# Expert outputs summed in memory by accumulating indirect DMAs, in place of a combine by gathers

## The chip, the cores and the metric

The kernel runs on one core of one Trainium2 chip. The metric is the device time of one execution in microseconds; the time before is the median of three runs.

## The reference

One layer of a decoder trunk over 1024 prompt rows and 64 sample rows of width 1024: token mixing, cross-attention, a mixture of experts, and a final norm. The part that the change touches:

```python
e_sel = jnp.einsum('tge,tg->te', e_logits, jax.nn.one_hot(g_idx, N_EXPERT_GROUPS, dtype=jnp.float32))
top_v, top_i = lax.top_k(e_sel, TOP_K_INNER)                       # 2 of 16 experts a row
top_w = jax.nn.softmax(top_v, axis=-1) * g_p
gates = jnp.sum(jax.nn.one_hot(expert_id, N_EXPERTS, dtype=jnp.float32) * top_w[..., None], axis=1)
hg = jnp.einsum('td,edf->tef', t, w_gate)
hu = jnp.einsum('td,edf->tef', t, w_up)
a = jax.nn.silu(hg) * hu * gates[..., None].astype(t.dtype)
y = jnp.einsum('tef,efd->td', a, w_down)
...
x = x + hierarchical_moe(rmsnorm(x, g_ffn), ...)
...
y_prompt = rmsnorm(yp, g_final)
y_sample = rmsnorm(ys, g_final)
```

## The kernel before

Rows are handled in 9 tiles of 128 (NT = 9, the last with the 64 sample rows). After the front stage and the attention the stream lies in SBUF as X (128 x 9 x 1024, float32). Three blocks follow, each of which starts when all engines have finished the one before.

**routing_block** norms X into xs, stores it to h_rows in memory, computes the router's logits, and sorts the 2 x 1088 pairs of row and expert by expert, each expert padded to whole tiles of 128. DVE works out the sort in a long chain of small steps; one-hot matrices big and A give, by 18 matrix products on TensorE (L1320), the table IDX: for each expert tile the 128 rows that it needs. POS holds the inverse: for each row, where its two results will lie in y_rows. WT holds the gates. TAB holds, for each tile, if an expert starts there and where its weights lie. How many tiles there are (17 to 32) is known on the chip alone; with this input there are 27.

**experts_block** runs one step per expert tile, written in tile_steps as 4 steps, a loop of 12, and a loop of 4 guarded steps each. All its products are split in three matmuls of 512 columns (split_product, L1459 to L1461), high and low parts of float32. Each engine has its own list of work, in order:

- POOL: fetch(j) gathers the 128 rows of tile j from h_rows into one of two buffers xg by an indirect DMA (L1540). It waits only for the turn of tile j-2, which frees the buffer.
- TensorE, step s: turn(s+1) turns xg of the next tile (8 transposes, L1650), gate_up(s) (24 matmuls), down(s-1) (12 matmuls), turn_a(s) (2 transposes, L1672).
- ACT, step s: copies the turned xT (L1564), takes the silu of gate_up(s) (L1576), copies aT after turn_a(s) (L1581), copies y of tile s-1 in two halves out of PSUM (L1588, L1590), and casts weight pieces (L1558) between these where an expert starts at tile s+2 or s+1. Then it issues the store of y to y_rows (L1594).
- DVE, step s: the low parts of all these, and silu times up (L1634).
- SP: loads the weights of experts ahead, three pieces of 1 MB each.

**combine_block** then gathers for each of the 9 tiles of the stream its rows of y_rows by POS, twice (L1734), adds them to X with the gates WT (L1764), norms (L1755, L1743, L1746, L1774) and stores.

Slots of padding gather row 0. In attention_stage SP also fills the part of y_rows from tile 17 on with 7.9 MB of x (L768), so that no unwritten memory is read.

Of the kernel before, what the change touches and what calls it, by code (L numbers as in the profile page):

```python
# [7 lines left out]
I32 = mybir.dt.int32  # L8
# [655 lines left out]
def attention_stage(nc, io, keep, base, x1_dram, kt_dram, vt_dram, y_dram):  # L664
# [34 lines left out]
    kv_ld, x_ld, fill_st = sem("kv_ld", 4), sem("x_ld", 3), sem("fill_st")  # L699
# [33 lines left out]
    def sp_program(sp):  # L733
# [409 lines left out]
def routing_buffers(nc, top, keep):  # L1143

    def sb(name, shape):
        nonlocal top
        top -= -(-int(np.prod(shape[1:])) * 4 // 64) * 64
        keep[name] = nc.alloc_sbuf_tensor_at("r_" + name, shape, F32, offset=top)
    sb("gffn", [P, D])
    sb("wr", [P, KC, NL2])  # L1150
    sb("brow", [1, NL2])
    sb("before", [P, P])
    sb("cst", [P, NCST])
    sb("tok", [P, 2, NT])
# [19 lines left out]
def routing_block(nc, io, keep, h_dram):  # L1174

    with ExitStack() as ctx:
# [3 lines left out]
        POS, WT, IDX, TAB = (keep[n] for n in ("pos", "wt", "idx", "tab"))  # L1180
# [4 lines left out]
        gffn, wr, brow, before, cst, tok, c_ld = (keep[n] for n in ("gffn", "wr", "brow", "before", "cst", "tok", "rc_ld"))  # L1185
# [18 lines left out]
        rk, bk, fl, rr, tt, pf = (sb(n, [P, K2]) for n in ("rk", "bk", "fl", "rr", "tt", "pf"))  # L1204
        cmp8 = sb("cmp8", [P, K2, NTHR - 1])
        A = sb("A", [P, K2, NTILE])
# [20 lines left out]
        def _(sp):  # L1227
            for p in range(3):
                load_piece(sp, io, keep, 0, p)
            for n in range(NT):  # L1230
                sp.wait_ge(xs_ok, n + 1)
                sp.dma_start(h_dram[n * P:(n + 1) * P, :], xs[:, n % XB, :]).then_inc(h_st[n % XB], 16)
                if n in (4, NT - 1):
                    for p in range(3):
                        sp.wait_ge(keep["w_ld"][p], 16 if n == 4 else 32)
                        load_piece(sp, io, keep, 1 if n == 4 else 2, p)
            for b in range(XB):
                sp.wait_ge(h_st[b], 16 * len(range(b, NT, XB)))
# [43 lines left out]
        def _(pe):  # L1282
# [36 lines left out]
            for i in range(K2):  # L1319
                last = pe.matmul(ps[:, 5, 0:NTILE], big[:, i, :], A[:, i, :], start=(i == 0), stop=(i == K2 - 1))  # L1320
# [3 lines left out]
        def _(dve):  # L1324
            dve.wait_ge(c_ld, 16 * keep["routing_loads"])
            for n in range(NT):
                dve.wait_ge(r_ok, 2 * SQ0 + 2 * n + 2)
                if n >= XB:
                    dve.wait_ge(tr_ps, SQ0 + n - XB + 1)
                    dve.wait_ge(h_st[n % XB], 16 * (n // XB))  # L1330
# [76 lines left out]
            for k in range(2):  # L1407
# [8 lines left out]
            dve.scalar_tensor_tensor(out=rr[:, :], in0=fl[:, :], scalar=-float(P), in1=rk[:, :], op0=ALU.mult, op1=ALU.add)  # L1416
            then(v(tt[:, :], bk[:, :], fl[:, :], ALU.add))
# [6 lines left out]
            then(v(A[:, :, :], bcast(tt[:, :], NTILE), itile[:, 0:NTILE].rearrange("p (o n) -> p o n", o=1).to_broadcast(  # L1424
                [P, K2, NTILE]), ALU.is_equal))
            for k in range(2):
                last = v(A[:, k * NT:(k + 1) * NT, :], A[:, k * NT:(k + 1) * NT, :], bcast(tok[:, 0, :], NTILE), ALU.mult)
# [20 lines left out]
            then(v(tef[:, :], end[:, NE - 1:NE].to_broadcast([P, NTAB]), later, ALU.is_gt))  # L1448
            then(r(used[:, 0:2], tef[:, :].rearrange("p (t o) -> p o t", o=2), AX_X, ALU.add))
            then(dve.tensor_scalar(TAB[:, 4, NE:NE + 2], used[:, 0:2], 16.0, None, ALU.mult))  # L1450
            dve.wait_ge(idx_ps, 1)
            dve.tensor_copy(IDX[:, :], ps[:, 5, 0:NTILE])
# [12 lines left out]
def experts_block(nc, io, keep, h_dram, y_dram):  # L1465
# [3 lines left out]
    with ExitStack() as ctx:  # L1469
# [5 lines left out]
        ps, ident, IDX, TAB = (keep[n] for n in ("ps", "ident", "idx", "tab"))  # L1475
# [5 lines left out]
        x_ld, y_st = sem("x_ld", 2), sem("y_st", 2)  # L1481
# [26 lines left out]

        def tile_steps(eng, emit):
# [3 lines left out]
            for lo, hi in ((4, MIN_TILES - 1), (MIN_TILES - 1, NTILE)):  # L1513
                with eng.Fori(0, (hi - lo) // 4) as i:
                    for u in range(4):
                        s = 4 * i + (lo + u)
                        if lo == 4:
                            emit(s, 4 + u)
                        else:
                            with eng.If(started(eng, s) >= 1):  # L1520
                                emit(s, 4 + u)
# [11 lines left out]

        @block.gpsimd
        def _(pool):
# [6 lines left out]
            for j in range(NTILE):  # L1542
                if j <= MIN_TILES:
                    fetch(j)
                else:
                    with pool.If(started(pool, j - 1) >= 1):
                        fetch(j)

        @block.scalar
        def _(act):  # L1550
# [20 lines left out]
            def step(s, like):  # L1571
# [25 lines left out]
            count = end(act, NE - 1)  # L1597
            stores = [act.value_load(TAB[0:1, 4, NE + par:NE + par + 1], min_val=16, max_val=8 * NTILE) for par in range(2)]
            done = [tail(act, 1 + h) for h in range(2)]
            act.wait_ge(y_st[0], stores[0])  # L1600
# [323 lines left out]
```

## Time and profile before

| | |
|---|---|
| median of 3 runs | 1100.28 us (1096.68 to 1102.17) |
| profiled execution, its own time | 1099.04 us |
| its span, first to last instruction | 1097.3 us |
| TensorE matmul busy | 940.6 us, 86% |
| mean granted TensorE clock | 0.936 |
| expert tiles, first gather to last y copied | 750.64 to about 1038 us |
| combine, first gather to the end | 1041.92 to 1097.3 us |

The table of stages tells, for each engine, how long it was busy in a stretch and how often, and the clock and DMA share there. The timeline tells when an instruction starts, how long it takes, and in brackets how long its engine was idle before it and what ended that. Times are from the start of the span; an engine's row with x8 is eight instructions in a row.

### The profile page before, as it was taken

The numbers are of one execution on the slowest core, as the hardware profiler recorded it, in microseconds if no ns is written. First come the engines' busy times: TensorE is split into PE (matmuls) and PEld (weight loads), VectorE is DVE, ScalarE is ACT, GpSimd is POOL, SyncE is SP. The second block draws the span as 40 slices with busy tenths as digits, with TensorE's granted clock in tenths as the row PEclk, the third lists the DMA queues.
The fourth block names the chain that finished last, engine by engine and source line by source line (L and its number), as shares of the span: only waits on it lengthen the run. The fifth ranks groups of instructions, "written<-read, shape, count | busy, mean of one in ns | idle before, by whom it ended". The sixth has DMA issues, their size and how long they took to land. (4 is left out here: it accounts for less than half of the span.)

```text
span 1097.3 us, 14558 instructions
## 1 busy us (share of the span) xinstructions
PE 940.6 (86%) x4765; PEld 760.7 (69%) x4766; DVE 431.7 (39%) x525; ACT 368.1 (34%) x545; POOL 127.7 (12%) x157
## 2 busy tenths in 40 slices
PE   6997999999999996898999997926999999989600
PEld 5776888888888683456888885715888887777400
DVE  5764121212121142223222222365646467575156
ACT  6662201221111041313112122403656566665212
POOL 0011000000001000000000001201112121211074
PEclk9998999999999998998999999965999999999855
DMA  9981110111108396581000001832587878983187
GB/s 379 349 296 30 48 39 1 39 39 39 39 20 305 148 387 266 214 312 39 1 1 1 29 1 61 323 134 77 205 300 254 300 252 301 338 330 134 59 278 246
DMA packets 37672, 181.39 MB, mean 165 GB/s; under 512 B 4299, under 2 KB 8779, under 8 KB 26970
## 3 DMA queue, kind: packets, MB, share of 16 engines
q1 hardware_dynamic: 26866, 141.83, 34.8%
q0 software_dynamic: 6864, 24.68, 7.2%
q10 hardware_dynamic: 3888, 14.16, 3.2%
q8 instruction: 34, 0.56, 0.2%
q14 instruction: 20, 0.16, 0.0%
HBM read 147.85 MB, written 40.78 MB: 172 GB/s over the span
## 5 line engine op out<-in xcount | busy, mean ns | idle before, releaser
L1618 DVE TENSOR_TENSOR Wl<-raw,Wh x48 | 109.9, 2292 | 75.5 <-ACT Wh L1558 75.2
L1558 ACT CAST Wh<-raw x48 | 91.6, 1911 | 58.3 <-issue 56.6
L1459 PE MATMUL ps<-Wh,e_xTh 128*128 x216 | 87.3, 404 | 6.9 <-issue 6.1
L550 PE MATMUL ps<-f_win_h,f_hTh 128*128 128x512 f32 x216 | 85.9, 398 | 0.6 <-DVE f_hTl L442 0.6
L1461 PE MATMUL ps<-Wh,e_xTl 128*128 x216 | 84.5, 391 | 0.0
L1460 PE MATMUL ps<-Wl,e_xTh 128*128 x216 | 84.5, 391 | 0.0
L552 PE MATMUL ps<-f_win_l,f_hTh 128*128 128x512 f32 x216 | 84.3, 390 | 0.0
L551 PE MATMUL ps<-f_win_h,f_hTl 128*128 128x512 f32 x216 | 84.1, 389 | 0.0
L1540 POOL DMA_INDIRECT e_xg<-h_rows,idx x28 | 48.1, 1719 | 250.1 <-PE ps L1650 201.7
L1459 PE MATMUL ps<-t_WKh,t_hTh 128*128 128x512 f32 x128 | 51.7, 404 | 6.2 <-ACT t_E L810 6.2
L1459 PE MATMUL ps<-f_rg_h,f_cTh 128*128 128x512 f32 x144 | 56.7, 394 | 0.0
L1461 PE MATMUL ps<-f_rg_h,f_cTl 128*128 128x512 f32 x144 | 56.2, 390 | 0.0
L1460 PE MATMUL ps<-f_rg_l,f_cTh 128*128 128x512 f32 x144 | 56.1, 390 | 0.0
L1459 PEld LDWEIGHTS ps<-Wh,e_xTh 128*128 128x128 f32 x216 | 40.8, 189 | 18.9 <-issue 11.1
L1459 PE MATMUL ps<-t_VWh,t_pTh 128*128 128x512 f32 x128 | 50.4, 394 | 2.4 <-DVE t_pTl L960 2.4
L1461 PE MATMUL ps<-t_WKh,t_hTl 128*128 128x512 f32 x128 | 50.9, 397 | 0.0
L1460 PE MATMUL ps<-t_WKl,t_hTh 128*128 128x512 f32 x128 | 50.8, 397 | 0.0
L1460 PE MATMUL ps<-t_VWl,t_pTh 128*128 128x512 f32 x128 | 49.8, 389 | 0.0
L1461 PE MATMUL ps<-t_VWh,t_pTl 128*128 128x512 f32 x128 | 49.8, 389 | 0.0
L1459 PE MATMUL ps<-Wh,e_aTh 128*128 (+1 forms) x108 | 42.9, 397 | 5.4 <-issue 5.4
L1461 PEld LDWEIGHTS ps<-Wh,e_xTl 128*128 128x128 f32 x216 | 40.7, 188 | 8.9
L550 PEld LDWEIGHTS ps<-f_win_h,f_hTh 128*128 128x128 f32 x216 | 40.6, 188 | 8.8 <-DVE f_hTl L442 0.9
(305 smaller groups left out, 1802.5 us busy)
## 6 DMA issues: line engine op xcount, KB each, us to landing
raw<-in_w_e SPq DMA_DIRECT2D x48, 1024.0 KB, 6.6
y_rows<-e_y ACTq DMA_DIRECT2D x27, 512.0 KB, 5.3
t_ring<-in_kc SPq DMA_DIRECT2D x8, 1024.0 KB, 17.4
t_ring<-in_vc SPq DMA_DIRECT2D x8, 1024.0 KB, 8.6
f_win_raw<-in_w_in SPq DMA_DIRECT2D x3, 2048.0 KB, 23.1
f_xin<-in_x SPq DMA_DIRECT2D x9, 512.0 KB, 3.3
x_rows<-f_xin SPq DMA_DIRECT2D x9, 512.0 KB, 2.6
y_rows<-in_x SPq DMA_DIRECT2D x1, 4608.0 KB, 17.8
```

What stands on the lines that cost most here:

```text
L550: pe.matmul(ps[:, bank, :], hTh[:, c, :], win_h[i][:, c, :], start=(c == 0), stop=False)
L551: pe.matmul(ps[:, bank, :], hTl[:, c, :], win_h[i][:, c, :], start=False, stop=False)
L552: last = pe.matmul(ps[:, bank, :], hTh[:, c, :], win_l[i][:, c, :], start=False, stop=(c == KC - 1))
L1459: pe.matmul(out, xh, wh, start=(n == 0), stop=False)
L1460: pe.matmul(out, xh, wl, start=False, stop=False)
L1461: last = pe.matmul(out, xl, wh, start=False, stop=(n == len(pairs) - 1))
L1540: pool.indirect_dma_start(xg[:, j % 2, :], None, h_dram[:, :], bass.IndirectOffsetOnAxis(ap=IDX[:, j:j + 1], axis=0)).then_inc(x_ld[j % 2] ...
L1558: act.copy(Wh[q][:, ds(off, PIECE)], raw[q][:, ds(off, PIECE)]).then_inc(hi_ok[q], 1)
L1618: dve.tensor_tensor(Wl[q][:, ds(off, PIECE)], raw[q][:, ds(off, PIECE)], Wh[q][:, ds(off, PIECE)].bitcast(F32), ALU.subtract).then_inc(lo_ ...
```

## The change

The combine by gathers goes. In its place:

- A running sum acc_rows (9 tiles of the stream and one of 128 rows for padding slots) lies in memory. SP stores X into it at the end of the routing block, 10 DMAs of 512 KB.
- IDX now holds for padding slots a row of its own behind the stream, not row 0. The one-hot product gives 64 columns and so the gate of each slot too, into GATE; DVE multiplies by it in L1634's place.
- For each finished tile POOL issues add(j), an indirect DMA that adds y to acc_rows at the rows IDX names. It waits for both halves of y and for the landing of add(j-1). ACT no longer stores.
- The last tile's y goes to the free place X[:, 8] and is added with the index list idx_last.
- The end, now inside experts_block: SP loads the 9 tiles of acc_rows into X, ACT squares, POOL takes the root, DVE multiplies in place, SP stores.
- POS and the fill of y_rows go.

```diff
-            for j in range(NTILE):
-                if j <= MIN_TILES:
-                    fetch(j)
-                else:
-                    with pool.If(started(pool, j - 1) >= 1):
-                        fetch(j)
+            def add(j):
+
+                pool.wait_ge(y_ok, 2 * j + 2)
+                pool.wait_ge(*((y_st, 16 * j) if j else (acc_st, 16 * (NT + 1))))
+                pool.indirect_dma_start(acc_dram[:, :], bass.IndirectOffsetOnAxis(ap=IDX[:, j:j + 1], axis=0), y[:, j % 2, :],
+                                        None, compute_op=ALU.add).then_inc(y_st, 16)
+
+            fetch(0)
+            with ExitStack() as maybe:
+                for s in range(NTILE):
+                    if s >= MIN_TILES:
+                        maybe.enter_context(pool.If(started(pool, s) >= 1))
+                    if s + 1 < NTILE:
+                        fetch(s + 1)
+                    if s >= 1:
+                        add(s - 1)
+            every, but_one = tail(pool, 2), sums(pool, 1)
+
+            pool.wait_ge(y_st, but_one)
+            pool.tensor_tensor(mark[:, 0:1], nhalf[:, :], nhalf[:, :], ALU.add)
+            pool.wait_ge(y_ok, every)
+            pool.tensor_tensor(mark[:, 1:2], nhalf[:, :], nhalf[:, :], ALU.add).then_inc(mark_ok, 1)
+            pool.wait_ge(mark_ok, 1)
+            pool.indirect_dma_start(acc_dram[:, :], bass.IndirectOffsetOnAxis(ap=keep["idx_last"][:, 0:1], axis=0), y_last,
+                                    None, compute_op=ALU.add).then_inc(y_st, 16)
...
@@ ACT, step s
                     if like >= 3:
-                        act.wait_ge(y_st[par], 8 * (s - 1 - par))
+                        act.wait_ge(y_st, 16 * (s - 2))
                     act.copy(y[:, par, 0:512], ps[:, 4, :]).then_inc(y_ok, 1)
                     act.wait_ge(dn_ps, 2 * s)
                     act.copy(y[:, par, 512:D], ps[:, 5, :]).then_inc(y_ok, 1)
                 round_piece(s + 1, (2,))
-                if like >= 1:
-                    act.wait_ge(y_ok, 2 * s)
-                    act.dma_start(y_dram[ds((s - 1) * P, P), :], y[:, par, :]).then_inc(y_st[par], 16)
...
@@ DVE, step s
-                dve.tensor_tensor(sg[:, :], sg[:, :], ps[:, 2 + like % 2, FE:2 * FE], ALU.mult).then_inc(a_ok, 1)
+                dve.scalar_tensor_tensor(out=sg[:, :], in0=sg[:, :], scalar=GATE[:, ds(s, 1)],
+                                         in1=ps[:, 2 + like % 2, FE:2 * FE], op0=ALU.mult, op1=ALU.mult).then_inc(a_ok, 1)
...
@@ SP, behind the weight loads
+            sp.wait_ge(y_st, sums(sp, 0))
+            for t in range(NT):
+                sp.dma_start(X[:, t, :], acc_dram[t * P:(t + 1) * P, :]).then_inc(r_ld[t][0], 16)
...
@@ routing_block, DVE
-            then(dve.scalar_tensor_tensor(out=pf[:, :], in0=tt[:, :], scalar=float(P), in1=rr[:, :], op0=ALU.mult,
-                                          op1=ALU.add))
-            then(dve.tensor_copy(POS[:, :], pf[:, :]))
...
             for k in range(2):
-                last = v(A[:, k * NT:(k + 1) * NT, :], A[:, k * NT:(k + 1) * NT, :], bcast(tok[:, 0, :], NTILE), ALU.mult)
+                own = slice(k * NT, (k + 1) * NT)
+                then(v(A[:, own, 0, :], A[:, own, 1, :], bcast(tok[:, 0, :], NTILE), ALU.mult))
+                last = v(A[:, own, 1, :], A[:, own, 1, :], bcast(WTr[:, k, :], NTILE), ALU.mult)
             last.then_inc(AB_ok, 1)
...
             dve.wait_ge(idx_ps, 1)
-            dve.tensor_copy(IDX[:, :], ps[:, 5, 0:NTILE])
+            dve.tensor_copy(GATE[:, :], ps[:, 5, NTILE:2 * NTILE])
+            then(dve.tensor_scalar(none[:, :], ps[:, 5, 0:NTILE], 0.0, pad[:, :], ALU.is_equal, ALU.mult))
+            then(dve.scalar_tensor_tensor(out=none[:, :], in0=none[:, :], scalar=-1.0, in1=ps[:, 5, 0:NTILE], op0=ALU.add,
+                                          op1=ALU.add))
+            then(dve.tensor_copy(IDX[:, :], none[:, :]))
```

POOL's queue in the tile loop. The rows of before, from the start of the block: e_xg is the gathered tile, e_tr_ps counts the turns of TensorE.

```order
L1534 UNCONDITIONAL_BRANCH [waits barrier_Pool_Activation_PE_DVE_SP_gather]
L1540 DMA e_xg<-h_rows,idx 128x1024 x2
L1540 DMA e_xg<-h_rows,idx 128x1024 [waits e_tr_ps] x16
L1495 TENSOR_LOAD tab
L1495 ISA x2
L1546 COMPARE_AND_BRANCH
L1540 DMA e_xg<-h_rows,idx 128x1024 [waits e_tr_ps]
```

The same place in the changed kernel: acc_rows is the running sum, e_y_ok counts the halves of y that ACT has copied, e_y_st the landed additions.

```order
L1578 UNCONDITIONAL_BRANCH [waits barrier_Pool_Activation_PE_DVE_SP_gather]
L1584 DMA e_xg<-h_rows,idx 128x1024 x2
L1584 DMA e_xg<-h_rows,idx 128x1024 [waits e_tr_ps]
L1591 DMA acc_rows<-e_y,idx 1280x1024 [waits acc_st,e_y_ok]
L1584 DMA e_xg<-h_rows,idx 128x1024 [waits e_tr_ps]
L1591 DMA acc_rows<-e_y,idx 1280x1024 [waits e_y_st,e_y_ok]
L1584 DMA e_xg<-h_rows,idx 128x1024 [waits e_tr_ps]
L1591 DMA acc_rows<-e_y,idx 1280x1024 [waits e_y_st,e_y_ok]
```

Eighteen gathers stood in a row; now the first three do, and then each gather has an accumulating DMA ahead of it.

TensorE at the seam of two steps, in the changed kernel (before, the rows are the same with L1672 and L1650): e_x_ld counts the landed gathers.

```order
L1742 MATMUL ps<-ident,e_sg 128x128 [waits e_aT_ok,e_a_ok]
L1742 MATMUL ps<-ident,e_sg 128x128
L1720 MATMUL ps<-ident,e_xg 128x128 [waits e_xT_ok,e_x_ld0]
L1720 MATMUL ps<-ident,e_xg 128x128 x7
L1522 TENSOR_LOAD tab
```

Nothing moved here: the turn of the next tile stands right behind turn_a, ahead of all other matmuls of the step.

## Rows read from the trace of the kernel before

**Rows 1.** The page: busy TensorE with its share of the span, and a DMA queue.
```profile
PE 940.6 (86%) x4765; PEld 760.7 (69%) x4766; DVE 431.7 (39%) x525; ACT 368.1 (34%) x545; POOL 127.7 (12%) x157
...
q0 software_dynamic: 6864, 24.68, 7.2%
```
**Rows 2.** By stages: length, PE, PEld, DVE, ACT, POOL busy; clock, DMA share, GB/s.
```profile
800.00:850.00 50.00, 49.42 (x242) 41.01 (x241) 29.44 (x24) 30.41 (x35) 9.63 (x5) 1.00 0.79 271
...
900.00:950.00 50.00, 46.83 (x225) 37.77 (x224) 33.98 (x26) 32.68 (x35) 10.00 (x5) 1.00 0.84 304
...
1037.00:1097.00 60.00, 0.00 (x0) 0.00 (x0) 33.98 (x27) 11.47 (x21) 32.35 (x36) 0.52 0.73 249
...
730.00:740.00 10.00, 0.00 (x0) 0.00 (x0) 9.10 (x33) 0.00 (x0) 0.00 (x0) 0.50 0.00 0
```
**Rows 3.** Timeline of POOL, gathers: start, us, engine, line, [idle before].
```profile
752.07 0.96 POOL L1540 DMA_INDIRECT e_xg<-h_rows,idx  x1 [0.30 <-issue]
...
789.47 2.43 POOL L1540 DMA_INDIRECT e_xg<-h_rows,idx  x1 [8.37 <-PE ps L1650]
798.78 0.94 POOL L1540 DMA_INDIRECT e_xg<-h_rows,idx  x1 [6.88 <-PE ps L1650]
```
**Rows 4.** Timeline of TensorE and ACT at T(1) and at T(26).
```profile
778.64 0.38 PE L1672 MATMUL ps<-ident,e_sg 128*128 128x128 f32 x2
778.86 1.04 PE L1650 MATMUL ps<-ident,e_xg 128*128 128x128 f32 x8
...
1025.76 0.39 PE L1459 MATMUL ps<-Wh,e_aTh 128*128 x1
...
1026.44 0.38 PE L1672 MATMUL ps<-ident,e_sg 128*128 128x128 f32 x2
...
1026.93 0.37 ACT L1581 CAST e_aTh<-ps 128x256 fp32r<-128x256 f32 x1 [2.63 <-PE ps L1672]
...
1028.29 0.59 ACT L1590 COPY e_y<-ps 128x512 f32<-128x512 f32 x1
1029.07 0.34 ACTq L1594 DMA_DIRECT2D y_rows<-e_y  x1
```
**Rows 5.** The tile e_xg: duration in ns and landing, min/median/max.
```profile
L1540 POOL DMA_INDIRECT e_xg<-h_rows,idx x28: 936/1640/2626, 750.6 to 998.2; - x28
...
DMA to landing us min/median/max: 4.2/6.7/11.7
```
**Rows 6.** Timeline of ACT in a step with a cast between.
```profile
997.44 0.36 ACT L1581 CAST e_aTh<-ps 128x256 fp32r<-128x256 f32 x1
...
1000.84 0.60 ACT L1590 COPY e_y<-ps 128x512 f32<-128x512 f32 x1
```
**Rows 7.** Timeline of TensorE after waits: slow and full pace.
```profile
759.58 1.94 PE L1650 MATMUL ps<-ident,e_xg 128*128 128x128 f32 x8 [2.45 <-DVE e_xTl L1623]
761.39 0.79 PE L1459 MATMUL ps<-Wh,e_xTh 128*128 x1
...
762.83 0.41 PE L1459 MATMUL ps<-Wh,e_xTh 128*128 x1
...
1032.22 0.77 PE L1459 MATMUL ps<-Wh,e_aTh 128*128 128x512 f32 x1 [5.40 <-issue]
...
1036.08 0.40 PE L1459 MATMUL ps<-Wh,e_aTh 128*128 128x512 f32 x1
```
**Rows 8.** Timeline of ACT: the last tile's y.
```profile
1036.87 1.07 ACT L1603 COPY e_y<-ps 128x512 f32<-128x512 f32 x2 [7.99 <-issue]
```
**Rows 9.** DMA issues: count, KB each, median us to landing.
```profile
y_rows<-e_y ACTq DMA_DIRECT2D x27, 512.0 KB, 5.3
...
out_y_s<-c_o SPq DMA_DIRECT2D x1, 256.0 KB, 2.9
```
**Rows 10.** Timeline of DVE and TensorE at the index matmuls of routing.
```profile
740.58 0.83 DVE L1427 TENSOR_TENSOR r_A<-r_A,r_tok 128x288 f32<-128x288 f32 x2
...
741.47 7.89 PE L1320 MATMUL ps<-r_A,r_big 128*128 128x32 f32 x36 [13.06 <-DVE r_A L1427]
```

More of the change, by code:

```diff
@@ L1179, in routing_block @@
         X, ps, ident, nhalf = keep["x"], keep["ps"], keep["ident"], keep["nhalf"]
-        POS, WT, IDX, TAB = (keep[n] for n in ("pos", "wt", "idx", "tab"))
+        WT, IDX, TAB, GATE = (keep[n] for n in ("wt", "idx", "tab", "gate"))
         K2 = 2 * NT
@@ L1236, in _ @@
                         load_piece(sp, io, keep, 1 if n == 4 else 2, p)
+            for n in range(NT + 1):
+                sp.dma_start(acc_dram[n * P:(n + 1) * P, :], X[:, n % NT, :]).then_inc(keep["acc_st"], 16)
             for b in range(XB):
[L1238 removed]
+                sp.wait_ge(h_st[b], 16 * (len(range(b, NT, XB)) + (b == 0)))
         @block.gpsimd
@@ L1532, in _ @@
                     load_piece(sp, io, keep, n, p)
+            sp.wait_ge(gu_ps, end(sp, NE - RING))
+            sp.dma_start(gf[:, :], io["g_final"].to_broadcast([P, D])).then_inc(g_ld, 16)
+            sp.wait_ge(y_st, sums(sp, 0))
+            for t in range(NT):
+                sp.dma_start(X[:, t, :], acc_dram[t * P:(t + 1) * P, :]).then_inc(r_ld[t][0], 16)
+            for t in range(NT):
+                sp.wait_ge(o_ok, t + 1)
+                if t < TS:
+                    sp.dma_start(io["y_p"][t * P:(t + 1) * P, :], X[:, t, :]).then_inc(o_st[t % 3], 16)
+                else:
+                    sp.dma_start(io["y_s"], X[0:ROWS_S, t, :]).then_inc(o_st[t % 3], 16)
+            for b in range(3):
+                sp.wait_ge(o_st[b], O0 + 16 * len(range(b, NT, 3)))
         @block.gpsimd
@@ L1591, in step @@
                 round_piece(s + 1, (2,))
-                if like >= 1:
-                    act.wait_ge(y_ok, 2 * s)
-                    act.dma_start(y_dram[ds((s - 1) * P, P), :], y[:, par, :]).then_inc(y_st[par], 16)
             tile_steps(act, step)
-            count = end(act, NE - 1)
-            stores = [act.value_load(TAB[0:1, 4, NE + par:NE + par + 1], min_val=16, max_val=8 * NTILE) for par in range(2)]
             done = [tail(act, 1 + h) for h in range(2)]
-            act.wait_ge(y_st[0], stores[0])
+            act.wait_ge(acc_st, 16 * (NT + 1))
             for h in range(2):
                 act.wait_ge(dn_ps, done[h])
-                act.copy(y[:, 0, h * 512:(h + 1) * 512], ps[:, 4 + h, :]).then_inc(y_ok, 1)
-            act.wait_ge(y_ok, done[1])
-            act.dma_start(y_dram[ds((count - 1) * P, P), :], y[:, 0, :]).then_inc(y_st[0], 16)
-            act.wait_ge(y_st[0], stores[0] + 16)
-            act.wait_ge(y_st[1], stores[1])
-            act.copy(sg[0:1, 0:1], ident[0:1, 0:1])
+                act.copy(y_last[:, h * 512:(h + 1) * 512], ps[:, 4 + h, :]).then_inc(y_ok, 1)
+            for t in range(NT):
+                act.wait_ge(r_ld[t][0], r_ld[t][1] + 16)
+                act.wait_ge(sq_ok, SQ0 + t)
+                act.activation(junk[:, :], X[:, t, :], ACT.Square, accum_out=st[:, 4 * t:4 * t + 1]).then_inc(sq_ok, 1)
         @block.vector
@@ L1641, in _ @@
             tile_steps(dve, step)
+            dve.wait_ge(g_ld, G0 + 16)
+            for t in range(NT):
+                dve.wait_ge(r_ok, 2 * SQ0 + 2 * t + 2)
+                dve.scalar_tensor_tensor(out=X[:, t, :], in0=X[:, t, :], scalar=st[:, 4 * t + 2:4 * t + 3],
+                                         in1=gf[:, :], op0=ALU.mult, op1=ALU.mult).then_inc(o_ok, 1)
         @block.tensor
```

168 lines of the change are left out of this document (61 added, 107 removed).

## The prediction

> **What bounds the kernel now.** I read the page's engine lines first: TensorE is busy for 86% of the span [rows 1]. The table by stages then says where that holds. In the loop over expert tiles (rows of 800 to 850 and 900 to 950 us) TensorE is busy for 47 to 49 us of 50 and the clock is at its full level; from 1037 us to the end it does nothing, while the DMA engines are at 0.73 [rows 2]. So there are two bounds: TensorE in the tile loop, and a transfer chain in the combine.
>
> The timeline gives one tile step on TensorE: turn(s+1), gate_up(s), down(s-1), turn_a(s), then the next turn at once. Two gathers that start as their turn ends are 9.31 us apart where nothing else interferes [rows 3]. Call the end of turn_a(s) T(s). T(1) is 778.64 + 0.38 = 779.02, T(26), of the last of 27 tiles (28 gathers, the last one spare), is 1026.44 + 0.38 = 1026.82 [rows 4]. These are 25 steps in 247.8 us, 9.91 each. The gathers lie outside this: before, POOL issues the gather of tile s+2 as soon as turn(s) is over, nearly two steps ahead of its use, and they land in 6.7 us (median; 4.2 to 11.7) [rows 5].
>
> **The new order on POOL.** In the new program POOL's queue is gather(k), add(k-2), gather(k+1), and so on, so gather(k) stands behind add(k-3). add(k-3) waits for both halves of y(k-3). ACT copies y(k-3) in its step k-2, after the copy of aT that follows turn_a(k-2), and so after T(k-2). But turn(k), which needs gather(k), is the first thing that TensorE does after T(k-2). The gather that used to be issued two steps ahead is now issued after TensorE already wants it, in each of the 25 steps (k = 3 to 27). gate_up, which does not need it, stands behind turn in TensorE's order and can't cover it.
>
> **The price of one step.** From T to T again:
> - T to the second half of y: aT starts 0.11 us after T (1026.93 less 1026.82). From that start to the end of y is 1.95 us (1028.29 + 0.59), and 4.00 us where a weight cast comes between (997.44 to 1001.44) [rows 4, 6]. The second is the case in 14 of the 26 steps of the trace. Mean (12 x 2.06 + 14 x 4.11) / 26 = 3.16.
> - ACT's end to POOL's start: 0.19, as ACT's own store has it (1028.88 to 1029.07) [rows 4].
> - The issue of the accumulating DMA. No row shows one. The nearest is the indirect gather: 0.94 to 2.63 us on POOL, median 1.64, and 0.30 to the next one [rows 3, 5]. I take 1.94; low end 1.24, high end 2.93. Nothing can make it less than the 0.94 of the same work of 128 row addresses.
> - The gather from issue to landing: I take the median 6.7, low end 4.2. It is the row of the same transfer beside weight loads and one other 512 KB transfer, as here.
> - turn to T: the 9.31 of the unhindered step.
> - The clock. After 2.45 us of waiting, and with the clock at its lower level, eight transposes took 1.94 us (1.04 at the full level) and three matmuls 1.44 where three take 0.68 [rows 4, 7]: 0.90 + 0.76 = 1.66. After 5.4 us of idling nine matmuls went at the slow pace, 3.86 against 2.04 [rows 7], which with the transposes gives 2.72 as the high end. The new idle time, some 12 us a step, is longer than either.
>
> Sum: 3.16 + 0.19 + 1.94 + 6.7 + 9.31 + 1.66 = 22.96. Over 25 steps 574.0, against 247.8: **+326.2 us**. Nothing on DVE or ACT becomes late by it, since both do the same work in 2.3 times the time. The weight loads are the same 48 MB over a longer time.
>
> **What else stands in the loop.** The store of y on ACT's queue goes (0.34 us of issue, no busy time). The gate rides as a per-row scalar on the DVE product that stands there already, under the cover of the down matmuls, twelve at a pace of 0.23 us [rows 4]: nothing; if that cover were gone it would be a fraction of a microsecond a step. The wait of add(j) for add(j-1) has some 23 us from issue to issue; it costs nothing unless an accumulate takes longer than that, and then the gather behind it would be late anyway.
>
> **The end.** Before, T(26) to the end of the span is 1097.3 - 1026.82 = 70.5 us. Until the last two y copies end (1036.87 + 1.07) it stays as it is: 11.1 us [rows 8]. Then POOL's marker operation (0.3) and the last accumulate. Its landing lies between that of a gather alone (6.7) and a gather followed by a store of 512 KB (6.7 + 5.3 = 12.0) [rows 5, 9], as though it read first and wrote after; I take 8. Then 9 loads and 9 stores, 4.7 + 4.5 MB = 9.2 MB. At 300 GB/s (249 was moved in the present end, 304 at 900 to 950 us) [rows 2] 30.6 us, and 2.9 for the last store [rows 9]. The square on ACT, the root on POOL and the product on DVE of each of nine tiles fit beside it: in the present end ACT is busy for 11.5 us and DVE for 34.0, two thirds of which go away [rows 2]. Sum 11.1 + 0.3 + 8 + 30.6 + 2.9 = 52.9: **-17.6 us** (from -19.2 with 6.7 and 304 GB/s to -7.3 with 12.0 and 249).
>
> **Routing.** The chain of small DVE steps is on the path here: TensorE idles 13.06 us before the index matmuls, waiting for A, and the first gather waits for what they give [rows 10]. Two more passes over A come (two such take 0.83 us), and a product and six small steps, each no more than half a pass (1.5); the two steps of pos go (-0.4): **+2.0**. The matmuls get 64 columns for 32; 36 of them took 7.89 us at the lower clock [rows 10], so it is from nothing to another 7.9; I take nothing, as their pace of 0.22 us is eight times the 0.027 that 32 columns take at 1.2 GHz. The 7.9 MB of filler for y_rows go, which can only relieve; I take nothing. The 5.2 MB of the new running sum leave after 713 us, and from 730 to 740 the DMA engines stand at 0.00 [rows 2]: nothing.
>
> **Sum:** the profiled execution took 1099.04 us (span 1097.3), 1.2 under the median of the three. 1099.04 + 326.2 - 17.6 + 2.0 = 1409.6, so **1410 us**, 28% slower.
>
> **Rivals.**
> 1. *Light.* Accumulate and gather are issued in 1.24 and land in 4.2, with no loss to the clock: 3.16 + 0.19 + 1.24 + 4.2 + 9.31 = 18.1 a step, +204.7; with the end at -19.2 and routing at +2 1287 us. For it: the loop moves its bytes over twice the time, so the DMA engines are less loaded than now. Against: the 5.4 us gap did lower the clock.
> 2. *Heavy.* The accumulate holds the gather behind it. All of POOL's indirect transfers go through one queue (q0) [rows 1]. If the accumulate takes the 12.0 us above and the gather's data (4.2 - 0.94 = 3.3) come only after: 3.16 + 0.19 + 12.0 + 3.3 + 9.31 + 2.72 = 30.7 a step, +519; with -7.3 and up to +10 about 1620 us. The Trainium skill bears on this. Collectives: The Full Stack, "The bandwidth ceiling: the fold count and why AG ≠ RS ≠ AR", says that an add in the DMA engines needs two source reads for each write and so runs at half the rate of a copy; no row here shows one. By that rule alone the accumulate's own reading would double, an estimate between my sum and this rival.
> 3. *Not slower.* The gather lands in time after all. That is so if y(k-3) is ready 0.19 + 1.94 + 6.7 = 8.8 us before T(k-2); it decides from there. Then the loop keeps 9.91 us a step and only the end gains: 1099.04 - 17.6 + 2.0 = 1083 us. Against it: y follows T by 2.06 us or more in every row, because the copy stands behind turn_a in ACT's order, before and after.
> 4. *The change isn't what it says*: add(j) bound by add(j-1), the accumulate alone over 30 us. Then the loop is 25 times that, over 1600 us. Nothing in the trace speaks for it; a 512 KB store lands in 5.3.
>
> **How the numbers follow.** My forecast (about 1340 to 1490) 0.63, light 0.12, heavy 0.19, not slower 0.03, the last 0.03. The range takes in the forecast, the light case and the lower part of the heavy one, 1280 to 1540. A run can tell 0.5%, some 5.5 us, from no change. All cases but the third are slower: faster 0.03, same 0.01, slower 0.96.
>
> **What the profile will show.** Right: in the loop TensorE idles 10 to 14 us before each turn and the trace names the gather's DMA; POOL's gather follows its accumulate by about 2 us and starts after TensorE's turn_a; the clock falls in each step; steps of 23 us; the combine's 70.5 us down to about 53. The split of a step's idle time between y, accumulate and landing shows which price was off. Wrong: gathers that land before turn_a ends, or steps of 10 us. If the steps are far over 25 us, the landing of the gather behind the accumulate is the term to look at.

## The result, and the profile after

The changed kernel takes **1433.59 us** (median of 4 runs, 1430.23 to 1435.33) beside 1101.12 us for the kernel before (4 runs on the same chip, 1096.68 to 1102.17). The ratio is 1.302, with an interval of 1.300 to 1.304: 30% slower, and 24 us above the 1410 us forecast.

The page of the changed kernel: engine lines, the granted clock by slices, and the costliest groups of two kinds:

```profile
PE 1003.7 (70%) x4765; PEld 807.6 (56%) x4766; DVE 416.2 (29%) x515; ACT 369.5 (26%) x544; POOL 152.5 (11%) x168
...
PEclk9989999999989999999967776767676766767675
...
L1720 PE MATMUL ps<-ident,e_xg 128*128 128x128 f32 x224 | 54.1, 422 | 317.3 <-DMA e_xg<-h_rows,idx 314.8
...
L1591 POOL DMA_INDIRECT acc_rows<-e_y,idx x26 | 56.2, 2160 | 536.1 <-ACT e_y L1661 536.1
```

TensorE runs the same 4765 matmuls as before [rows 1] and its share falls from 86% to 70%. Its turns (L1720) wait 314.8 us for the gather's DMA, and POOL's accumulates (L1591) wait 536.1 us for ACT's copy of y: the chain that the forecast named. From slice 22 on, the tile loop, the clock is at 0.6 to 0.7 where it stood at the full level before [rows 2].

One stretch of the loop by stages (length, PE, PEld, DVE, ACT, POOL busy; clock, DMA share, GB/s), to be set beside rows 2:

```profile
900.00:1000.00 100.00, 52.85 (x206) 42.41 (x205) 22.57 (x19) 23.08 (x28) 12.38 (x8) 0.73 0.37 105
```

And one step of it in the timelines of TensorE, ACT and POOL, in that order:

```profile
1025.65 0.38 PE L1742 MATMUL ps<-ident,e_sg 128*128 128x128 f32 x2
1036.64 1.97 PE L1720 MATMUL ps<-ident,e_xg 128*128 128x128 f32 x8 [10.61 <-DMA e_xg<-h_rows,idx]
1038.52 0.79 PE L1474 MATMUL ps<-Wh,e_xTh 128*128 x1
...
1042.50 0.40 PE L1474 MATMUL ps<-Wh,e_xTh 128*128 x1
...
1048.65 0.38 PE L1742 MATMUL ps<-ident,e_sg 128*128 128x128 f32 x2
1062.15 1.97 PE L1720 MATMUL ps<-ident,e_xg 128*128 128x128 f32 x8 [13.12 <-DMA e_xg<-h_rows,idx]
```
```profile
1026.14 0.37 ACT L1652 CAST e_aTh<-ps 128x256 fp32r<-128x256 f32 x1 [2.63 <-PE ps L1742]
...
1027.48 0.59 ACT L1661 COPY e_y<-ps 128x512 f32<-128x512 f32 x1
```
```profile
1028.35 1.59 POOL L1591 DMA_INDIRECT acc_rows<-e_y,idx  x1 [18.68 <-ACT e_y L1661]
1030.24 0.98 POOL L1584 DMA_INDIRECT e_xg<-h_rows,idx  x1 [0.31 <-issue]
1053.67 2.65 POOL L1591 DMA_INDIRECT acc_rows<-e_y,idx  x1 [22.45 <-ACT e_y L1661]
1056.62 0.98 POOL L1584 DMA_INDIRECT e_xg<-h_rows,idx  x1 [0.30 <-issue]
```

Read as one chain: turn_a ends at T = 1026.03, y is copied by 1028.07, the accumulate starts at 1028.35, the gather at 1030.24, the turn at 1036.64 (10.61 us of idle TensorE), the next T is 1049.03. The first nine matmuls of the step start between 1038.52 and 1042.50, where the tenth does: 0.44 us apart, where the full pace is 0.23. In the next step a cast comes first on ACT, and the wait is 13.12.

By T, as in the prediction: T(1) is 788.00 (before 779.02), T(26) 1391.30 (before 1026.82) and the span 1433.6 us. So the 25 steps take 603.3 us, 24.13 each (before 9.91): +355.5. The part before T(1) is 9.0 us longer, and from T(26) to the end it takes 42.3 us in place of 70.5: -28.2.

The two indirect transfers, gather and accumulate (duration in ns, and landing, min/median/max):

```profile
L1584 POOL DMA_INDIRECT e_xg<-h_rows,idx x28: 957/980/1859, 758.5 to 1374.2; - x28
...
DMA to landing us min/median/max: 4.6/6.0/9.2
```
```profile
L1591 POOL DMA_INDIRECT acc_rows<-e_y,idx x26: 1583/2644/2652, 790.1 to 1393.8; - x26
...
DMA to landing us min/median/max: 6.0/7.2/9.9
```

The end of the program, POOL, then DVE, then SP's own queue:

```profile
1400.15 0.19 POOL L1606 TENSOR_TENSOR e_mark<-nhalf 128x1 f32<-128x1 f32 x1 [4.72 <-DMA acc_rows<-e_y,idx]
...
1400.76 1.58 POOL L1610 DMA_INDIRECT acc_rows<-x,idx_last  x1 [0.28 <-POOL e_mark L1608]
1411.88 0.19 POOL L1614 TENSOR_SCALAR ast<-ast 128x1 f32<-128x1 f32 x1 [9.54 <-ACT e_junk L1672]
...
1414.89 1.28 POOL L1614 TENSOR_SCALAR ast<-ast 128x1 f32<-128x1 f32 x1
1416.26 0.55 POOL L1617 TENSOR_TENSOR ast<-ast,nhalf 128x1 f32<-128x1 f32 x1
```
```profile
1414.84 1.28 DVE L1710 SCALAR_TENSOR_TENSOR x<-x,ast,e_gf 128x1024 f32<-128x1024 f32 x1 [0.72 <-POOL ast L1617]
```
```profile
1406.78 4.52 SPq L1568 DMA_DIRECT2D x<-acc_rows  x9
```

Nine products follow each other at 2.00 us between 1412.84 and 1430.12; from the second on DVE idles 0.71 us before each, until POOL's root is there.

### The profile page after: what moved, and what is told of

Its sections match the earlier page's. It is cut to its first block and busy times, and to the rows that moved or that the text cites. A ratio compares the mean times of both kernels' runs of the same rounds, so it can differ in the third digit from the quotient of the medians.

```text
span 1433.6 us, 14419 instructions
## 1 busy us (share of the span) xinstructions
PE 1003.7 (70%) x4765; PEld 807.6 (56%) x4766; DVE 416.2 (29%) x515; ACT 369.5 (26%) x544; POOL 152.5 (11%) x168
## 5 line engine op out<-in xcount | busy, mean ns | idle before, releaser
L1720 PE MATMUL ps<-ident,e_xg 128*128 128x128 f32 x224 | 54.1, 422 | 317.3 <-DMA e_xg<-h_rows,idx 314.8
L1720 PEld LDWEIGHTS ps<-ident,e_xg 128*128 128x128 f32 x224 | 43.3, 220 | 323.7 <-DMA e_xg<-h_rows,idx 178.5
L1591 POOL DMA_INDIRECT acc_rows<-e_y,idx x26 | 56.2, 2160 | 536.1 <-ACT e_y L1661 536.1
L1474 PE MATMUL ps<-Wh,e_xTh 128*128 x216 | 103.8, 481 | 0.3 <-issue 0.3
L1687 DVE TENSOR_TENSOR e_xTl<-ps,e_xTh 128x1024 fp32r<-128x1024 f32 x28 | 34.3, 1224 | 221.1 <-ACT e_xTh L1635 221.1
L1475 PE MATMUL ps<-Wl,e_xTh 128*128 x216 | 97.6, 452 | 0.0
L1476 PE MATMUL ps<-Wh,e_xTl 128*128 x216 | 95.5, 442 | 0.0
L1635 ACT CAST e_xTh<-ps 128x1024 fp32r<-128x1024 f32 x28 | 28.3, 1012 | 246.6 <-PE ps L1720 246.6
L1475 PEld LDWEIGHTS ps<-Wl,e_xTh 128*128 128x128 f32 x216 | 50.2, 232 | 10.2
L1476 PEld LDWEIGHTS ps<-Wh,e_xTl 128*128 128x128 f32 x216 | 48.7, 226 | 12.1
L1698 DVE SCALAR_TENSOR_TENSOR e_sg<-e_sg,gate,ps 128x256 f32<-128x256 f32 x27 | 13.0, 480 | 133.6 <-ACT e_sg L1647 133.6
```

Source lines behind the costliest of these rows:

```text
L1474: pe.matmul(out, xh, wh, start=(n == 0), stop=False)
L1475: pe.matmul(out, xh, wl, start=False, stop=False)
L1476: last = pe.matmul(out, xl, wh, start=False, stop=(n == len(pairs) - 1))
L1591: pool.indirect_dma_start(acc_dram[:, :], bass.IndirectOffsetOnAxis(ap=IDX[:, j:j + 1], axis=0), y[:, j % 2, :], None, compute_op=ALU.add) ...
L1635: act.copy(xTh[like % 2][:, :, :], turned).then_inc(xTh_ok, 1)
L1687: dve.tensor_tensor(xTl[like % 2][:, :, :], turned, xTh[like % 2][:, :, :].bitcast(F32), ALU.subtract).then_inc(xT_ok, 1)
```

## The experiments

Ratios are to the kernel before, measured on the same chip, each with its interval of 95%. "Step" is the mean over the 25 steps from T(1) to T(26), split into TensorE's wait for the gather and the rest.

### 1. Is it the place of the gather behind y, without any accumulate?

The kernel before, with nothing changed but a wait: the gather of tile j waits for the second half of y(j-3), as it does behind add(j-3) in the changed kernel.

```diff
             def fetch(j):
+                if j >= 3:
+                    pool.wait_ge(y_ok, 2 * j - 4)
```

> The kernel before with one added wait: gather(k), k from 3 on, waits until y of tile k-3 is copied, nothing else of the change. Theory (the wait alone makes most of the loss): a step is 3.16 + 0.28 + 6.0 + 9.31 + 2.5 = 21.2 us instead of 9.91, 1101 + 25 x 11.3 = about 1384 us. Rival (the accumulates make it): near 1101 us.

Measured: 1396.22 us (1395.54 to 1398.66), ratio 1.268 (1.264 to 1.273). Step 21.65 = 10.00 of wait + 11.65. TensorE's waits in the tile loop (us in total, times, longest):

```profile
PE ps L1652 <- DMA e_xg<-h_rows,idx: 250.1, 25, 13.3
```

The order alone makes (21.65 - 9.91) x 25 = 294 us of the 355.5. What is left, 24.13 - 21.65 = 2.48 us a step or 62 us, comes with the accumulate: 2.02 between the end of y and the start of the gather (2.77 us for 0.75), 0.28 from there to the turn, and 0.17 from the turn to T.

### 2. Gathers issued earlier

If the place of the gather is the cause, moving it up in POOL's queue must give the time back, with all accumulates kept. One gather earlier (the buffers xg stay two; the guards of the optional tiles move with it):

```diff
-            fetch(0)
+            for j in range(2):
+                fetch(j)
...
-                    if s + 1 < NTILE:
-                        fetch(s + 1)
+                    if s + 2 <= MIN_TILES:
+                        fetch(s + 2)
+                    elif s + 2 < NTILE:
+                        with pool.If(started(pool, s + 1) >= 1):
+                            fetch(s + 2)
```

In the two others each gather stands two and three places earlier, with three and four gathers at the start and s + 3 and s + 4 in place of s + 2.

> As the run before it, but the gather only one place earlier, gather(k) ahead of add(k-3). Theory: it is issued after add(k-4), so 3.16 + 0.28 + about 2.4 us after T(k-3), lands 6.0 later at T(k-3) + 11.8, and turn(k) can start then, 2.5 us after T(k-2). Two steps then take 11.8 + 9.31 to 10.3 = 21.1 to 22.1, one 10.6 to 11.1: 1095 to 1108 us, TensorE waiting 1 to 4 us a step for the gather. Rival (transfers themselves): the same as two places earlier.

Measured: 1185.7 us (1181.12 to 1189.19), ratio 1.075 (1.070 to 1.080): a miss. The steps are not even: they alternate between some 9.3 and 21.3 us, mean 14.28. POOL's timeline, then SP's queue and TensorE's turns (L1724):

```profile
984.78 2.64 POOL L1591 DMA_INDIRECT acc_rows<-e_y,idx  x1 [14.61 <-ACT e_y L1665]
987.73 0.98 POOL L1584 DMA_INDIRECT e_xg<-h_rows,idx  x1 [0.30 <-issue]
997.42 2.03 POOL L1591 DMA_INDIRECT acc_rows<-e_y,idx  x1 [8.71 <-DMA acc_rows<-e_y,idx]
999.75 0.98 POOL L1584 DMA_INDIRECT e_xg<-h_rows,idx  x1 [0.30 <-issue]
```
```profile
986.48 1.26 SPq L1169 DMA_DIRECT2D raw<-in_w_e  x2
```
```profile
998.51 1.96 PE L1724 MATMUL ps<-ident,e_xg 128*128 128x128 f32 x8 [9.12 <-DMA e_xg<-h_rows,idx]
...
1010.73 1.04 PE L1724 MATMUL ps<-ident,e_xg 128*128 128x128 f32 x8
```

The gather that TensorE waits for at 998.51 is the one of 987.73. The accumulate ahead of it waited for y alone, but the gather lands in 10.7 us where the expectation had 6.0. SP issues two weight pieces of 1 MB beside it (986.48), as soon as gate_up of an expert's last tile is over. In the changed kernel, where gate_up stands behind the wait, that is 21.7 to 23.4 us after T for eight of the twelve pairs, when the step's gather has long landed; in this short step it is 6.4 us after T. Ten waits of 6.1 to 9.1 us, 82.6 of TensorE's 85.2, are all of this kind: their gathers land in 9.0 to 10.8 us with weight pieces in flight. Gathers with hardly any beside them land in 5.1 to 6.8. No run isolates the weight loads; the rows of experiment 4 show the same.

The accumulates now do wait for the landing of the one before, 8.71 us at 997.42, which the expectation had left out and the prediction had set at nothing. But the gather behind that one (999.75) lands at 1005.46, and the turn at 1010.73 has no wait before it. None of the six gathers behind such an accumulate is waited for here.

> The changed kernel with one edit: on POOL each gather stands two places earlier, gather(k) ahead of add(k-4) instead of add(k-2), so that it is issued after add(k-5). Theory (the position of the gather in POOL's queue makes the loss): it is issued some 4 us after T(k-4) and needed at T(k-2), 18.6 us later; it lands in 6 to 7 us. TensorE no longer waits, steps fall from 24.1 to about 9.9 us, and the time is 1434 - 25 x 14.2 = about 1078 us. Rival (the accumulating transfers themselves load the DMA engines or POOL): steps stay above 12 us, 1130 us or more.

Measured: 1093.12 us (1088.37 to 1097.64, 9 runs), ratio 0.993 (0.991 to 0.996). Step 10.49. This is 340 us less than the changed kernel, with the same accumulates, but 15 us more than expected. TensorE still waits for a gather here and there, 5.1 us in all; the rest is spread over the steps, whose part from turn to T takes 10.32 us where it took 9.93 before:

```profile
PE ps L1724 <- DMA e_xg<-h_rows,idx: 5.1, 5, 2.7
...
POOL acc_rows L1591 <- DMA acc_rows<-e_y,idx: 126.2, 18, 9.0
```

(The waits in the tile loop, of TensorE and of POOL.) Now 18 of the accumulates are released by the landing of the one before, 126.2 us in all; in the changed kernel none was.

> Gather(k) ahead of add(k-5), in the order of time in which the two can start. With two places steps were 10.5 us: the gather still stood behind an add that waits up to 9 us for the add before it to land (9.5 us). Theory: with three places the gather no longer waits for that and TensorE gets it in time; what is left is DMA share and the copies of y that wait for adds, steps 9.9 to 10.2: 1077 to 1085 us. Rival (the add chain itself or the loaded DMA engines are the bound): 1090 us or more, as with two places.

Measured: 1078.13 us (1074.89 to 1083.63), ratio 0.977 (0.973 to 0.982). Step 10.15, wait for the gather 0.00. T(1) 782.19, T(26) 1036.06, span 1078.4. The table by stages:

```profile
800.00:900.00 100.00, 98.81 (x486) 82.06 (x485) 54.29 (x46) 57.76 (x69) 35.05 (x21) 1.00 0.92 276
900.00:1000.00 100.00, 90.32 (x419) 72.14 (x418) 68.56 (x50) 64.36 (x68) 34.84 (x18) 0.98 0.95 311
```

TensorE is busy and at its full clock as it was before [rows 2]. POOL still waits for the landings of its own accumulates (95.5 us, 16 times), but there are enough gathers ahead to hide it. So gathers that stand three places further ahead turn a kernel that is 30% slower than before into one that is 2.3% faster. The loop costs (10.15 - 9.91) x 25 = 6 us more than before, the part before T(1) 3, and the end gives back 28.2 (70.5 to 42.3).

### 3. What does the add cost over a plain scatter?

The changed kernel, but the indirect DMA of the 26 tiles writes where it added.

```diff
-                                        None, compute_op=ALU.add).then_inc(y_st, 16)
+                                        None).then_inc(y_st, 16)
```

> The changed kernel in its own order, but the DMAs of the tiles write y to their rows without adding (the last tile still adds); the sums are left out, all waits stay. It prices the adding. Theory (the add reads its destination too, and its issue is dearer): issue on POOL falls from 1.58 to 2.65 us to about 1, the gather behind it lands up to 1.5 us sooner; steps fall from 24.1 to 21.5 to 23 us, 1370 to 1406 us. Rival (adding is free): 1434 us.

Measured: 1391.82 us (1389.18 to 1394.61), ratio 1.263 (1.258 to 1.268). Step 22.71 = 10.71 + 12.0. The two transfers:

```profile
L1591 POOL DMA_INDIRECT acc_rows<-e_y,idx x26: 978/2037/2052, 785.0 to 1353.5; - x26
...
DMA to landing us min/median/max: 3.3/4.4/9.0
```
```profile
L1584 POOL DMA_INDIRECT e_xg<-h_rows,idx x28: 958/962/2449, 754.1 to 1334.0; - x28
...
DMA to landing us min/median/max: 4.1/4.8/8.8
```

The add itself is worth 24.13 - 22.71 = 1.42 us a step: each issue is 0.61 us shorter without it (0.98 and 2.04 for 1.58 and 2.65), and the gather behind it lands in 4.8 in place of 6.0. Its own landing falls from 7.2 to 4.4. So the adding transfer takes 1.6 times as long to land as the writing one, but only 1.2 us of that reaches the gather behind it.

### 4. TensorE's order: gate_up ahead of the turn

gate_up(s) doesn't need the gather of tile s+1. In the changed kernel, TensorE does it before turn(s+1):

```diff
+                gate_up(s, like, started(pe, s), place(pe, s))
                 turn(s + 1, like + 1)
-                gate_up(s, like, started(pe, s), place(pe, s))
```

> The changed kernel with one edit on TensorE: gate_up(s) stands ahead of turn(s+1). Theory (gate_up needs no gather and only stands behind the waiting turn): 5.5 us of matmuls move into the wait; a step is 12.6 us to the gather's landing, 2.0 for the turn, 2.7 to 3.7 for down and 0.4 for turn_a, about 18: 1434 - 25 x 6.1 = about 1281 us. Rival (the step is bound by a chain through gate_up): 1434 us.

Measured: 1337.13 us (1333.18 to 1338.3), ratio 1.211 (1.207 to 1.214). Step 20.09, and in the first half of the loop of two kinds, 16.7 and 23.8. The first is near the one expected; the second is not. POOL, SP's queue and TensorE in one of those:

```profile
1015.87 2.65 POOL L1591 DMA_INDIRECT acc_rows<-e_y,idx  x1 [16.22 <-ACT e_y L1661]
1018.83 0.98 POOL L1584 DMA_INDIRECT e_xg<-h_rows,idx  x1 [0.30 <-issue]
```
```profile
1016.83 1.26 SPq L1169 DMA_DIRECT2D raw<-in_w_e  x2
```
```profile
1010.84 0.38 PE L1742 MATMUL ps<-ident,e_sg 128*128 128x128 f32 x2
...
1028.55 1.97 PE L1720 MATMUL ps<-ident,e_xg 128*128 128x128 f32 x8 [11.75 <-DMA e_xg<-h_rows,idx]
```

T is 1011.22. In this step weight casts stand ahead of the copy of y on ACT, so the accumulate starts 4.65 us after T and the gather 7.6, as in the changed kernel. What is new is the landing: this gather takes 9.7 us, where that of the 16.7 us steps takes 5.6 to 6.5. gate_up now ends 5.6 us after T, and SP issues two weight pieces right then (1016.83), beside the gather. So gate_up covers 5.6 us, and the wait of 11.75 us that follows is nearly as long as without the edit (12.31 on average); with it the clock falls again. The cover is worth 4.0 us a step of the 14.2 that were lost: the order on TensorE softens the late gather, and doesn't replace an early one.

### 5. What is the clock worth?

Matmuls of 512 columns into a free bank of PSUM, with no use, fill TensorE's wait ahead of each turn, 40 in one kernel and 52 in the other.

```diff
+                if like >= 2:
+                    n, off = started(pe, s), place(pe, s)
+                    pe.wait_ge(xT_ok, s + 1)
+                    pe.wait_ge(lo_ok[0], n)
+                    for _ in range(40):
+                        pe.matmul(ps[:, 7, :], xTh[like % 2][:, 0, :], Wh[0][:, ds(off, 512)], start=True, stop=True)
                 turn(s + 1, like + 1)
```

> The changed kernel with 40 extra matmuls of 512 columns into an unused PSUM bank ahead of each turn from step 2 on, in the time in which TensorE waits for the gather (9.1 us of the 10 to 14). Theory (part of a step's cost is the granted clock, halved after the wait): the clock stays near 2.4 GHz, turn to the end of turn_a falls from 11.5 to about 9.5 us, steps from 24.1 to about 22.0, 1434 - 53 = about 1381 us. Rival (the clock is lost to something else): no change, 1434 us, or slower where the extra work overshoots.

Measured with 40: 1417.6 us (1410.28 to 1421.24), ratio 1.284 (1.278 to 1.289), a miss. The filling was too short for half of the steps: where 3.4 to 4.6 us of the wait were left (13 steps) the eight transposes took 1.88 to 1.97 us, in one of them 1.25; where 1.5 us or less were left (10 steps), 1.04 to 1.09.

> As with 40 extra matmuls, but 52 (11.8 us). With 40, 4.6 us of waiting were left ahead of the turn, the transposes still took 1.97 us and the next ten matmuls went at the slow pace, so the clock was lost again. Theory (the clock is worth about 2 us a step): with at most 2 us of waiting left it stays; steps with a weight cast fall from 25.0 to about 23.1, those without from 22.8 to about 21.9, where the extra work overshoots by about 1.5 us; mean 22.5, 1434 - 40 = about 1394 us, and transposes at 1.04 us. Rival (no gain to be had from the clock): steps as with 40, 23.6 us, or longer by the overshoot, 1418 us or more.

Measured with 52: 1412.66 us (1412.07 to 1414.9), ratio 1.285 (1.280 to 1.289). The same place in the timelines of the first and of the second kernel:

```profile
1000.29 1.97 PE L1720 MATMUL ps<-ident,e_xg 128*128 128x128 f32 x8 [4.59 <-DMA e_xg<-h_rows,idx]
```
```profile
1005.31 1.09 PE L1720 MATMUL ps<-ident,e_xg 128*128 128x128 f32 x8 [1.40 <-DMA e_xg<-h_rows,idx]
...
1015.95 12.10 PE L1763 MATMUL ps<-Wh,e_xTh 128*128 x52 [0.34 <-issue]
1027.88 1.04 PE L1720 MATMUL ps<-ident,e_xg 128*128 128x128 f32 x8
```

After 4.59 us of idling the eight transposes take 1.97 us, after 1.40 us or none 1.04 to 1.09. With 52 the part of a step from turn to T falls from 11.8 to 10.2 us, 1.6 us; in the step shown for the changed kernel from 12.39 to 9.47. The data come as late as before, so the slow pace isn't theirs: it is the lower clock (0.50 of the full one in the changed kernel from 1040 to 1042 us). But the time gained is 0.8 us a step (24.13 to 23.32), since 12.1 us of filling is longer than many waits, and delays the turn by what it is too long. The expected 1394 us needed a filling that ends just as the gather lands.

### 6. The start and the end, on the faster version

With the gather three earlier, the row for padding is stored into h_rows with the last tile of the stream and no longer with the first, so that DVE waits for one store fewer in the norm of routing (the waits on that store move with it):

```diff
-                if n == 0:
+                if n == NT - 1:
```

> As the run before it, and the extra store of the 128 padding rows of h_rows comes after the last tile of routing instead of the first. Theory (the second read of buffer 0 delays the norm pipeline of routing): 2 us less than the run before it. Rival (that store is hidden): the same.

Measured: 1077.23 us (1074.08 to 1080.02), ratio 0.976 (0.973 to 0.979). The 2 us expected can't be told from none. Its median is the lowest of this study, 2.4% under the kernel before and 25% under the changed one, but the medians of the run before it and of the one after it lie between its lowest and its highest.

Then, on top of it, DVE's product of a tile in the end waits for the root of two tiles ahead:

```diff
-                dve.wait_ge(r_ok, 2 * SQ0 + 2 * t + 2)
+                dve.wait_ge(r_ok, 2 * SQ0 + 2 * min(t + 2, NT - 1) + 2)
```

> As e8, and in the end DVE's product of tile t waits for the root of tile t+2 (the last for tile 8). In the changed kernel this end goes at 2.00 us a tile: DVE's product 1.28 us, POOL's scalar step 1.28 beside it where alone it takes 0.19, then the root 0.55, then DVE again. Theory (POOL's step can't go beside DVE's product and both wait for each other in turn): with roots in store DVE's products follow each other at 1.3 us, the first starts 2.6 us later, the last ends about 3 us sooner: 1074 us. Rival (POOL's pace is the bound whatever DVE waits for): products still at 2.0 us after the first three, and the end 1 to 2 us later.

Measured: 1077.9 us (1077.02 to 1080.32), ratio 0.978 (0.974 to 0.981): no gain, the rival's case. POOL and DVE there:

```profile
1058.93 1.28 POOL L1618 TENSOR_SCALAR ast<-ast 128x1 f32<-128x1 f32 x1
1060.29 0.55 POOL L1621 TENSOR_TENSOR ast<-ast,nhalf 128x1 f32<-128x1 f32 x1
```
```profile
1058.88 1.28 DVE L1714 SCALAR_TENSOR_TENSOR x<-x,ast,e_gf 128x1024 f32<-128x1024 f32 x1 [0.71 <-POOL ast L1621]
...
1068.88 3.68 DVE L1714 SCALAR_TENSOR_TENSOR x<-x,ast,e_gf 128x1024 f32<-128x1024 f32 x3 [0.71 <-POOL ast L1621]
```

No product waits for the root of its own tile any more, and the pace is still 2.00: POOL's first small step, which takes 0.19 us alone, lasts 1.28 beside a product, until that is over, and its 0.55 us follow. Only the last three products, behind the last root, run 1.2 us apart. POOL sets the pace. From T(26) (1032.02) to the end it takes 44.0 us, 1.9 more than without the edit, because the first product starts 3.5 us later and the tiles behind it catch up only in part. The Trainium skill ("SBUF — State Buffer", "Who interferes with whom") says that a DVE instruction with two SBUF inputs contends with a GpSimd instruction that reads SBUF, and that whichever issues second is blocked until the first is done; the 1.28 us, as long as the product, agree with it.

## Why the prediction was right, and which terms were off

**What bounds, and the new order on POOL: right.** In each step the gather starts after T, and TensorE waits 10 to 14 us. Experiment 1 makes a wait of 7.4 to 13.3 us with the order alone, and the last version of experiment 2 removes it by the order alone.

**The price of one step: 24.13 us for 22.96, +29.3 us over the 25 steps.** The terms, means over the 25 steps unless a median is named:

| term | forecast | measured |
|---|---|---|
| T to the second half of y | 3.16 | 3.34 |
| ACT's end to POOL's start | 0.19 | 0.28 |
| start of the accumulate to start of the gather | 1.94 | 2.49 (1.58 or 2.65, and 0.30) |
| gather, issue to landing | 6.7 | 6.0 median; 6.20 to the turn's start |
| turn to T, with the clock | 9.31 + 1.66 = 10.97 | 11.82 |

Two terms were mis-sized, and two errors cancel, which is luck: the gather's landing was 0.5 us too high and the issue 0.55 too low. The issue of the accumulate was taken from the gather's rows [rows 5], and is longer than these by about what the add costs. The turn to T is the larger: 0.85 us a step. 9.31 was the step of two gathers with nothing between, which is the best of the loop [rows 3]; 25 steps of before have a mean of 9.91. A forecast over 25 steps should have started from the mean, and the 0.6 us between were there to be read in rows 4. The rest is the clock. 1.66 was priced after a wait of 2.45 us [rows 7], and a wait of 10.61 us has eight slow transposes and nine slow matmuls, 12.39 us in all from turn to T. The high end of 2.72 [rows 7] was nearer for such a step, whose difference to experiment 5 is 2.9 (12.39 and 9.47). On the mean the clock takes 1.6 us by experiment 5 (11.82 to 10.19) and 1.9 beside the same part before (9.93).

**What else stands in the loop: right for this kernel, and only for it.** The gate on DVE shows nowhere in a wait of TensorE, and no accumulate waits for the one before. At short steps the second does not hold: in experiment 2 accumulates wait for each other (18 times with two places), though TensorE's long waits don't come from there. What the prediction had no term for is the weight loads. It called them the same bytes over a longer time, which fits the changed kernel; when they leave hangs on gate_up, and experiments 2 and 4 move them into the gather's landing.

**The end: -28.2 us for -17.6.** Four terms of it:

| term | forecast | measured |
|---|---|---|
| T(26) to the last copy of y | 11.1 | 7.5 |
| to the last accumulate | 0.3 | 2.0 |
| its landing | 8 | 6.0 |
| loads, norm and stores | 33.5 | 26.8 |

In the first, TensorE starts the last down 2.29 us after turn_a in place of 5.40 [rows 7]; that the guards of the last steps are nested in the changed kernel, where before they stood one after another, is the likely reason (5.45 in experiment 1, which has the guards of before, and 2.28 to 2.40 in all other runs), but no run here isolates it. The second is longer because the marker waits for the landing of the accumulate before (the row at 1400.15, 4.72 us). The last is the largest of the four. It assumed 300 GB/s, and the stretch from 1412 us to the end moves 368:

```profile
1412.00:1433.00 21.00, 0.00 (x0) 0.00 (x0) 11.56 (x9) 9.07 (x16) 15.07 (x18) 0.50 0.96 368
```

It also said that the roots on POOL fit beside it. They set the pace of 2.00 us a tile. The DMA share is at 0.96 in the same stretch, so the transfers may be just as near to their bound; whether faster roots would bring anything wasn't tested.

**Routing: +9.0 us at T(1) for +2.0.** In the profiled execution 3.3 us of it are there before routing starts (DVE's first xs at 685.68, before at 682.37), and belong to nothing that the change does there. Of the rest 2.2 come in the norm (DVE's first xs to its last), 2.3 in the chain of small steps on DVE and behind the index matmuls (1.0 ahead of them, 1.2 from their end to the first gather), and 1.2 from the first gather to T(1). The 2.3 are the term of the prediction, which had 2.0. In the norm DVE waits for a store of h_rows, which has the store of the padding rows more in front of it:

```profile
698.62 2.53 DVE L1337 SCALAR_TENSOR_TENSOR r_xs<-x,r_st,r_gffn 128x1024 f32<-128x1024 f32 x2 [7.65 <-DMA h_rows<-r_xs]
```

But that isn't shown to be the cause. The norm takes 30.1 us before and 29.5 in experiment 1, 32.3 in the changed kernel, and between 29.5 and 33.1 in the runs with the same new routing; without the extra store ahead (experiment 6) it takes 30.3. Part of the 9 is this spread of single executions: T(1) is 781.16 in experiment 1, which has the routing of before, and 782.19 with gathers three places earlier, which has the new one. The 64 columns in place of 32 cost nothing, as forecast (7.94 us for 7.89).

**The sum:** 1099.04 + 355.5 - 28.2 + 9.0 = 1435.3 against 1409.6. The error of 25.7 us is 29.3 in the loop, 7.0 before it, and 10.6 the other way in the end.

**The rivals.** *Light* needed 18.1 us a step: neither an issue of 1.24 nor a landing of 4.2 came with the accumulate, and the clock fell. *Heavy* needed 30.7: the accumulate's landing is 7.2, not 12.0, and the gather behind it isn't held until it has landed (it lands 6.0 after an issue 2 us behind the accumulate's). The rule of two reads for a write that stood beside it (the Trainium skill, "Collectives: The Full Stack", "The bandwidth ceiling: the fold count and why AG ≠ RS ≠ AR") would double the transfer; here it lands in 7.2 us for 4.4 without the add, 1.6 times, and the step pays 1.42 us for it (experiment 3). *Not slower* was the wrong way for this order: y came 3.34 us after T. Gathers that land before T are what the last version of experiment 2 makes by other means: 1078 us, where the rival had 1083. The fourth, accumulates bound by each other at over 30 us, is refuted by landings of 7.2.

## What to carry to other kernels

A queue is in order: before a transfer that waits for a result is put on an engine's queue, write down which prefetch then stands behind it, when that result comes, and who needs the prefetch; here gathers that stand three places earlier are worth 355 us (1433.6 to 1078.1). Count how far ahead the prefetch must stand with the landing that it will have in the shortened steps, not in the slow ones: other transfers move too when the wait goes, and here a gather that landed in 6 us took 10 beside the weight loads. Price a repeated step from the mean of the loop, not from its cleanest instance.

## What the runs showed of the hardware

- An accumulating indirect DMA of 128 rows of 4 KB holds POOL for 1.58 or 2.65 us in the changed kernel (gather 0.98, plain scatter 0.98 or 2.04) and lands in 7.2 us where the DMA engines are at 0.37, in 9.4 us (median, gathers two places earlier) at 0.86 to 0.91; a plain scatter lands in 4.4 (medians).
- An indirect gather of the same size with two or three loads of 1 MB beside it landed in 10.2 to 10.8 us in nine steps of the version with gathers one place earlier, and in 5.1 to 6.8 where there were hardly any beside it.
- Where accumulates wait for each other's landing (gathers two places earlier), POOL starts them 8.0 to 13.0 us apart, 10.5 on average, which is about a tile's step of this loop.
- After 1.40 us of idling TensorE's eight transposes took 1.09 us, near the pace of 2.4 GHz, and after 4.59 us 1.97, that of 1.2 GHz. Between them single steps differ: 1.82 after 1.94 us, 1.29 after 2.77, 1.25 after 3.95 (experiment 5).
- A 128x1 step on POOL takes 0.19 us alone and 1.28 us beside a DVE product with two inputs in SBUF, exactly as long as the product.
